# Gate panels of 1024 columns in a seven-product block form, with the sums of weights on GpSimd

**Trace summary.** One profiled execution on the slowest core, in us unless ns is written; L12 is line 12 of the kernel. 1 busy time (PEld: TensorE's weight loads), 2 busy tenths in 40 slices (PEclk: granted clock), 3 DMA queues, 4 the chain that ended last, 5 costly groups with the idle time before them and its releaser, 6 DMA issues.

```text
span 3311.2 us, 39162 instructions
## 1 busy us (share of the span) xinstructions
PE 3293.0 (99%) x15262; PEld 2733.0 (83%) x15262; DVE 1884.9 (57%) x2068; ACT 1511.4 (46%) x1906; POOL 279.0 (8%) x237
## 2 busy tenths in 40 slices
PE   8999999999999999999999999999999999999999
PEld 7888888888888888888888888888888888888887
DVE  5466655555555656555555555575555555555555
ACT  5454445444444444454444445455444444444443
POOL 0111240000000102400000011160000000000000
PEclk9999999999999999999999999999999999999999
DMA  8665555666666655556666675554665666666665
GB/s 296 193 197 165 160 173 164 205 194 193 190 197 204 179 171 159 171 166 188 207 192 189 193 214 172 171 179 141 197 186 189 188 191 192 192 188 191 192 192 167
DMA packets 324279, 619.71 MB, mean 187 GB/s; under 512 B 24960, under 2 KB 29440, under 8 KB 322944
## 3 DMA queue, kind: packets, MB, share of 16 engines
q1 hardware_dynamic: 324096, 617.22, 62.1%
HBM read 609.80 MB, written 7.34 MB: 186 GB/s over the span
## 4 chain that ended last, share of the span: by engine, by line
PE 61%; DVE 0%; issue 0%; ACT 0%; ACTq 0%
PE G L900 57%; PE PT L662 2%; PE PO L773 1%; PE PS L745 1%; PE PS L747 0%; PE G L894 0%; PE PS L800 0%; PE PS L799 0%; PE PO L766 0%; PE PS L821 0%; DVE arena L1194 0%; PE PO L810 0%; ACT w_hi L914 0%; PE PS L822 0%; DVE yz L1260 0%
## 5 line engine op out<-in xcount | busy, mean ns | idle before, releaser
L1166 DVE TENSOR_TENSOR w_lo<-raw,w_hi 128x1024 fp32r<-128x1024 f32 x1132 | 1405.6, 1243 | 1384.7 <-ACT w_hi L914 1363.1
L914 ACT ACTIVATE w_hi<-raw 128x1024 fp32r<-128x1024 f32 x1132 | 1196.5, 1058 | 1688.4 <-PE G L900 1670.8
L900 PE MATMUL G<-w_hi,xh 128*128 128x512 f32 x3200 | 1273.0, 398 | 0.0
L900 PE MATMUL G<-w_hi,xl 128*128 128x512 f32 x3200 | 1249.1, 390 | 0.0
L900 PE MATMUL G<-w_lo,xh 128*128 128x512 f32 x3200 | 1246.7, 390 | 0.0
L900 PEld LDWEIGHTS G<-w_hi,xl 128*128 128x128 f32 x3200 | 601.1, 188 | 128.9
L900 PEld LDWEIGHTS G<-w_hi,xh 128*128 128x128 f32 x3200 | 601.6, 188 | 120.2 <-issue 2.7
L900 PEld LDWEIGHTS G<-w_lo,xh 128*128 128x128 f32 x3200 | 602.2, 188 | 118.9
L900 PE MATMUL G<-w_hi,yh 128*128 128x512 f32 x1304 | 514.9, 395 | 8.7 <-DVE w_lo L1166 8.7
L900 PE MATMUL G<-w_hi,yl 128*128 128x512 f32 x1304 | 509.2, 391 | 0.0
L900 PE MATMUL G<-w_lo,yh 128*128 128x512 f32 x1304 | 508.5, 390 | 0.0
(11 more groups left out here) (163 smaller groups left out, 1370.6 us busy)
## 6 DMA issues: line engine op xcount, KB each, us to landing
raw<-in_w_in SPq DMA_DIRECT2D x624, 512.0 KB, 3.7
raw<-in_w_gate_up SPq DMA_DIRECT2D x176, 512.0 KB, 3.7
raw<-in_w_down SPq DMA_DIRECT2D x88, 512.0 KB, 3.6
raw<-in_w_branch SPq DMA_DIRECT2D x64, 512.0 KB, 3.9
raw<-in_w_out SPq DMA_DIRECT2D x64, 512.0 KB, 4.5
raw<-in_w_mem_kv SPq DMA_DIRECT2D x32, 512.0 KB, 5.7
raw<-in_w_o SPq DMA_DIRECT2D x32, 512.0 KB, 3.7
raw<-in_w_o_dil SPq DMA_DIRECT2D x16, 512.0 KB, 3.7
```

Of the source, the lines that this page charges most:

```text
L900: mm = M.matmul(G[b % 2][:, t, :], a[:, blk.kk + k, tok], w[:, c % RING, j, :], start=(k == 0 and q == 0), stop=(k == blk.kt - 1 and q == 2))
L914: A(ringed(w_hi, blk, c), ringed(raw, blk, c), ACT.Copy).then_inc(hi_done, 1)
L1166: V.tensor_tensor(ringed(w_lo, blk, c), ringed(raw, blk, c), ringed(w_hi, blk, c).bitcast(F32), ALU.subtract).then_inc(lo_done, 1)
```

**Starting point.**

| | before |
|---|---|
| median of 3 (lowest to highest) | 3312.29 us (3312.0 to 3312.94) |
| profiled execution | 3312.98 us, span 3311.2 us |
| PE busy | 3293.0 us (99%) |
| DVE busy | 1884.9 us (57%) |
| ACT busy | 1511.4 us (46%) |
| POOL (GpSimd) busy | 279.0 us (8%) |
| granted TensorE clock | 0.999 |
| DMA | 187 GB/s mean |

**Reference program.**

```python
h = rms_norm(x, norm_g)
u = h @ w_in                               # 256 x 2048 by 2048 x 15944
... gates = split_cols(u)[-1]              # 4 branches x 2048 columns
gate_all = gates.reshape(B, S, N_BRANCH, D_MODEL)
for n, (y, z) in enumerate(((y_a, a_z), (y_b, b_z), (y_c, c_z), (y_m, m_z))):
    branch = y.reshape(B, S, W).astype(dt) * jax.nn.silu(z)
    merged = merged + jax.nn.sigmoid(gate_all[:, :, n]) * (branch @ w_branch[n])
return x + merged @ w_out
```

**Change tried.** For branches c, m and b of the first two layers, two gate blocks become one panel of 1024 columns, followed by its two merge blocks. In a panel a pair of k tiles is a 2 x 2 block of tokens (two token tiles by two k tiles) times a 2 x 2 block of weights (two k tiles by two column halves). For six of the eight pairs (steps 0, 1, 2, 4, 5, 6) the eight block products become seven, in the Winograd form: 21 matmuls in place of 24. Steps 3 and 7 stay with eight. GpSimd forms the sums of weights for each of these steps (`w_sums`), into two buffers, and before the panels the sums of tokens (`x_forms`). The sums are split by ACT and DVE like weights. The partial results lie in all eight PSUM banks; after step 6 ACT copies four out (`stem`), GpSimd adds them across (`cross`), and DVE adds the rest after step 7 (`gather`). In panels and their merges the ring is six long; read-outs then come six units behind the split. Side stages of branches m and b stand four chunks apart, not five, and the transposes of the merged rows stand earlier.

```diff
+WIDE_RING = 6
+WIDE = 2 * NB
+STEPS = KD // 2
+SEVEN = (0, 1, 2, 4, 5, 6)
...
+                if br in WIDE_BRANCHES:
+                    if n % 2 == 0:
+                        out.append(Block(("panel", l, br, n // 2), ("in", l), G0 + BRANCH_ROW[br] * D + n * NB, "x", 0, KD, "panel", WIDE))
+                else:
+                    out.append(Block(("gate", l, br, n), ("in", l), G0 + BRANCH_ROW[br] * D + n * NB, "x", 0, KD, "sigmoid"))
...
+def in_units():
+    units, loads = [], []
+    for b, blk in enumerate(BLOCKS):
+        if blk.kind != "panel":
+            for s in range(blk.chunks):
+                units.append((b, "plain", s, len(loads)))
+                loads.append((b, s))
+            continue
+        for s in range(STEPS):
+            k0 = len(loads)
+            loads += [(b, 2 * s), (b, 2 * s + 1)]
+            if s in SEVEN:
+                units += [(b, "low", s, k0 + 1), (b, "first", s, k0), (b, "sums13", s, None), (b, "sums24", s, None)]
+            else:
+                units += [(b, "row", 2 * s, k0), (b, "row", 2 * s + 1, k0 + 1)]
+    return units, loads
...
+U_SLOT, U_PREV, _n = in_slots([BLOCKS[b].wide and not any(c in range(n, n + RING) for n in FIRST_WIDE.values()) for c, (b, _w, _s, _r) in enumerate(UNITS)], 1)
+R_SLOT, R_PREV, R_COUNT = in_slots([BLOCKS[b].wide for b, _s in LOADS], 2)
...
+R_BEHIND = [max(U_PREV[:c + 1]) for c in range(N_CHUNKS)] + [N_CHUNKS]
+BEHIND = {c: range(max(R_BEHIND[c], 0), R_BEHIND[c + 1]) for c in range(N_CHUNKS)}
...
-                at(end_of("merge", l, "b", n) + 2 + half, "m_feed", l, n, half)
+        for i in range(len(SEVEN)):
+            at(r + 147 + 2 * i, "forms", l, i)
+        e = end_of("merge", l, "b", 2)
+        for i, c in enumerate((e - 1, e, e, e + 1, e + 1, e + 2, e + 3, e + 4)):
+            at(c, "m_feed", l, i // 2, i % 2)
...
+        sums = over("sums", "arena", 0, [P, 2, 4, NB], F32)
+        form_hi = over("form_hi", "arena", 8192, [P, len(SEVEN), 4, P], F32R)
+        form_lo = over("form_lo", "tmp", 0, [P, len(SEVEN), 4, P], F32R)
+        form = [tmp[:, 3072 + 512 * i:3584 + 512 * i].rearrange("p (f t) -> p f t", t=P) for i in range(2)]
+        whole = squares[:, 0:512].rearrange("p (k t) -> p k t", t=T)
+        six, five = tmp[:, 3072:3584], tmp[:, 3584:4096]
...
+            def three(bank, of_h, of_l, c, n, start, stop):
+                cols = slice(n * NB, (n + 1) * NB)
+                M.matmul(bank, of_h, high_of(c)[:, cols], start=start, stop=False)
+                M.matmul(bank, of_h, low_of(c)[:, cols], start=False, stop=False)
+                return M.matmul(bank, of_l, high_of(c)[:, cols], start=False, stop=stop)
+            def by_token(k, t):
+                return xh[:, k, t * P:(t + 1) * P], xl[:, k, t * P:(t + 1) * P]
+            def by_form(s, f):
...
+            def panel(b, blk):
+                l, n = blk.name[1], PANEL_N[b]
+                if n:
+                    pe.wait_ge(x_banks_free, 2 * n)
+                if b == FIRST_PANEL[l]:
+                    turned(pe, PT_OF["tail", "b", l, H - 1])
+                    pe.wait_ge(ps_free, PS_OF["b_qk", l, H - 1] + 1)
+                    pe.wait_ge(y_ready, Y_OF["norm", "b", l, H - 1] + 1)
+                    pe.wait_ge(forms_done, len(SEVEN) * (l + 1))
+                for c in range(blk.first, blk.end):
+                    _b, what, s, _r = UNITS[c]
+                    first, last = s == SEVEN[0], s == SEVEN[-1]
+                    pe.wait_ge(lo_done, c + 1)
+                    if what == "low":
+                        three(PT[0], *by_token(2 * s + 1, 0), c, 0, first, False)
+                        mm = three(PT[1], *by_form(s, 3), c, 1, first, False)
+                    elif what == "first":
+                        if first:
+                            pe.wait_ge(gm_free[0], blk.before[0])
+                        mm = three(G[0][:, 0, :], *by_token(2 * s, 0), c, 0, first, last)
+                    elif what == "sums13":
+                        three(G[0][:, 1, :], *by_form(s, 0), c, 0, first, last)
+                        if first:
+                            pe.wait_ge(gm_free[1], blk.before[1])
+                        mm = three(G[1][:, 0, :], *by_form(s, 2), c, 1, first, last)
+                    elif what == "sums24":
+                        three(G[1][:, 1, :], *by_form(s, 1), c, 0, first, last)
+                        mm = three(PS, *by_token(2 * s + 1, 1), c, 1, first, False)
+                    else:
+                        end = s == KD - 1
+                        for t, banks in enumerate(((PT[0], PT[1]), (PS, PO))):
+                            for h, bank in enumerate(banks):
+                                mm = three(bank, *by_token(s, t), c, h, bank is PO and c == FIRST_ROW[b], end)
+                    mm.then_inc(mm_done, 1)
+                    between(c)
...
+            def stem(b):
+                _, l, br, m = BLOCKS[b].name
+                act.wait_ge(mm_done, SUMS_UNIT[b, SEVEN[-1]] + 1)
+                if b == FIRST_PANEL[l]:
+                    freed(act, b - 1)
+                    act.wait_ge(forms_done, len(SEVEN) * (l + 1))
+                else:
+                    act.wait_ge(merge_done, MERGE_N[BLOCKS[b - 1].name] + 1)
+                A(sig_wide[:, 0, 0:NB], G[0][:, 0, :], ACT.Copy)
+                A(five, G[0][:, 1, :], ACT.Copy).then_inc(gm_free[0], 1)
+                A(sig_wide[:, 1, 0:NB], G[1][:, 0, :], ACT.Copy)
+                A(six, G[1][:, 1, :], ACT.Copy).then_inc(gm_free[1], 1)
+            def wide_sigmoid(b):
+                by = scale_of(b)
+                act.wait_ge(x_banks_free, 2 * PANEL_N[b] + 2)
+                for t in range(TT):
+                    last = A(sig_wide[:, t, :], sig_wide[:, t, :], ACT.Sigmoid, scale=by[:, t:t + 1])
+                last.then_inc(wide_sig, 1)
...
+            for c in range(N_CHUNKS):
+                if c < KD // CK:
+                    mem_high(c)
+                split(c)
+                if c == 10:
+                    act.wait_ge(pars_in, 16)
+                    act.wait_ge(lb_shifted, 1)
+                    for l in range(DEPTH):
+                        last = A(le[l], par("lb", l), ACT.Exp)
+                    last.then_inc(lb_exp, 1)
+                for e in BEHIND[c]:
+                    ended = ENDS.get(e)
                     later = ended is not None and BLOCKS[ended].kind == "bias"
                     if ended is not None and not later:
                         read_out(ended)
-                    if c >= RING:
-                        between(c - RING)
+                    if e in STEM_ENDS:
+                        stem(STEM_ENDS[e])
+                    if e - 1 in ENDS and BLOCKS[ENDS[e - 1]].kind == "panel":
+                        wide_sigmoid(ENDS[e - 1])
+                    between(e)
...
+            def split(c):
+                dve.wait_ge(hi_done, c + 1)
+                if U_PREV[c] >= 0:
+                    dve.wait_ge(mm_done, U_PREV[c] + 1)
+                n = size_of(c)
+                V.tensor_tensor(low_of(c)[:, 0:n], source_of(c), high_of(c)[:, 0:n].bitcast(F32), ALU.subtract).then_inc(lo_done, 1)
+            def gather(b):
+                pn = PANEL_N[b]
+                dve.wait_ge(mm_done, BLOCKS[b].end)
+                dve.wait_ge(crossed, pn + 1)
+                for t in range(TT):
+                    both = X[:, 2 * t:2 * t + 2, :].rearrange("p a n -> p (a n)")
+                    V.tensor_tensor(sig_wide[:, t, :], both, sig_wide[:, t, :], ALU.add).then_inc(x_banks_free, 1)
...
-                        V.tensor_tensor(sig[:], g, sig[:], ALU.mult).then_inc(gm_free[b % 2], 1)
+                        V.tensor_tensor(by, g, by, ALU.mult).then_inc(gm_free[blk.g], 1)
                         freed(dve, b)
-                        V.tensor_tensor(dst, sig[:], dst, ALU.add).then_inc(merge_done, 1)
+                        V.tensor_tensor(dst, by, dst, ALU.add).then_inc(merge_done, 1)
...
+            def x_forms(l, i):
+                k, n = 2 * SEVEN[i], FORM_N["forms", l, i]
+                if n >= 2:
+                    pool.wait_ge(forms_done, n - 1)
+                if n:
+                    pool.wait_ge(forms_ready, n)
+                link(V.tensor_tensor(whole, xh[:, k:k + 2, :].bitcast(F32), xl[:, k:k + 2, :].bitcast(F32), ALU.add))
+                a11, a21, a12, a22 = (whole[:, j, t * P:(t + 1) * P] for j in range(2) for t in range(TT))
+                f = form[i % 2]
+                link(V.tensor_tensor(f[:, 0, :], a21, a22, ALU.add))
+                V.tensor_tensor(f[:, 2, :], a11, a21, ALU.subtract)
+                link(V.tensor_tensor(f[:, 1, :], f[:, 0, :], a11, ALU.subtract))
+                V.tensor_tensor(f[:, 3, :], a12, f[:, 1, :], ALU.subtract).then_inc(forms_ready, 1)
+            def w_sums(b, s):
+                n = SUMS_N[b, s]
+                r = UNITS[SUMS_UNIT[b, s] - 2][3]
+                for k in (r, r + 1):
```

(188 more changed lines are left out.)

100 lines of the change are left out of this document (65 added, 35 removed).

**Outcome.** Slower: a run takes 5.9% more time than it did.

| | before | after |
|---|---|---|
| median (lowest to highest), 4 runs each | 3312.14 us (3311.86 to 3312.94) | 3507.59 us (3506.22 to 3514.06) |
| ratio after to before, 95% interval | | 1.0594 (1.0575 to 1.0612) |
| span of the profiled execution | 3311.2 us | 3504.4 us |
| PE busy | 3293.0 us (99%) | 3328.2 us (95%) |
| DVE busy | 1884.9 us (57%) | 2276.5 us (65%) |

A forecast was written before the change was run, and what follows sets the result against it. The prediction took TensorE to set the pace where the change acts, with the turns between panels not fitting. It summed 3312 - 49 (fewer matmuls) + 45 (turns) + 16 (panel starts and ends) to about 3322 us, range 3282 to 3350 us.

The forecast's parts named there:

- within a panel the rows of steps 3 and 7 about make this up: Inside a panel: the two steps without sums offset the added split and GpSimd work of the seven-product steps; nothing added.
- The turn from panel to panel: Between panels: copies, sums across and next sums free both G buffers 4 to 5 us late, ten turns, 45 us.
- The saving of 49 us: TensorE in the panels: 18 of 192 matmuls dropped, 4.1 us a panel, 49 us over twelve panels.
- Start and end of the panels: Each layer: last token sums wait on branch b, transposes on last merges; about 8 us a layer, 16 us.
- The other side: At the turns: faster GpSimd subtracts have next sums ready, turns cost nothing, about 3279 us; chance of faster 0.38.

**Why the prediction was wrong.**

The forecast was slower, at 3322 us with a range of 3282 to 3350 us; the kernel took 3507.59 us. The direction was right, since the turns and the ends of the panels did cost more than the saving, but the size was far off: what made it was not among the terms. (The terms of the forecast, 3312 - 49 + 45 + 16, add up to 3324 us; the slip of 2 us changes nothing.)

**The main cause.** While GpSimd reads SBUF, it and VectorE's instructions with two operands in SBUF take turns, instruction by instruction. With the sums of weights on GpSimd two splits of 1024 columns took 4.6 us in a row, where one takes 1.23 us undisturbed, and a panel with its merges took 67.7 us against 54.4 us for what it replaced. With GpSimd kept busy by fills of the same buffers, which read nothing, splits were back at 1.23 us, a panel took 56.1 us and the kernel 3367.17 us: 140 of the 195 us went with that reading, the clock that came back with it included. The product with one operand in PSUM stayed at 1.21 us beside GpSimd's sums. The Trainium skill says the same in "SBUF — State Buffer", section "SBUF: two separate sides": the pair of ports that VectorE and GpSimd share is an exclusive lock, held for a whole instruction, and a VectorE operation with two SBUF inputs contends only against a GpSimd operation that reads. The product with one operand in PSUM and the splits beside fills agree with that rule.

**The step that failed: "within a panel the rows of steps 3 and 7 about make this up".** The forecast gave each of the six steps with sums 4.3 us of VectorE and 4.5 us of GpSimd against 4.8 us of TensorE, said that the two engines hinder each other, and let the two steps without sums make good the loss, so that inside a panel nothing was added. It had the numbers, a split of 1.86 us beside GpSimd and a sum of 512 columns of 2.29 us, but took them for a partial slowing of two engines that go on side by side. They are waits, as the trace of the kernel before showed already:

```profile
475.27 1.80 DVE L1166 TENSOR_TENSOR w_lo<-raw,w_hi 128x1024 fp32r<-128x1024 f32 x1 [0.52 <-ACT w_hi L914]
```

This split began while a sum of GpSimd ran (474.68 to 475.99 us) and ended 1.08 us after it; the next sum, of 2.29 us, began at 475.95 us and ended 1.17 us after the split. Each waited for the other and then took about its own time.

If the two take turns, their times add. VectorE was busy for 42.5 us of a panel when the sums had 8 columns (212.36 us in five panels), of which the gather and the two products that read PSUM, 4.8 us, don't count: 38 us. GpSimd's sums are, from undisturbed rows, six steps of 1.90 + 1.31 + 1.31 us and four sums across of 1.31 us: 32 us. Together that is 70 us, an estimate made after the result, against the measured 67.7 us and the 50 us that 222 matmuls at 0.227 us need. In the changed kernel's trace VectorE was busy for 60.5 of the 67.7 us, so it was held up for 18.0 us a panel; the rest of GpSimd's 32 us would lie beside the 4.8 us of PSUM reads and VectorE's 7.2 us of idle time, which comes to 30.0 us. With 70 us a panel the forecast would have been 3312 + 12 x (70 - 54.4) + 16, some 3515 us.

**The turn from panel to panel.** The forecast was that the G buffers come free 4 to 5 us late, since four copies (2.5 us), four sums across (6 us) and the next panel's first sums (5 us) stand in a chain. The place was right, and the chain took about that long (2.0, 6.6 and 6.0 us at the first turn, 661.91 to 676.72 us), but TensorE waited 8.1 us a turn there. Between VectorE's two products that free G stand two splits, and these took 5.12 us beside GpSimd's sums. With GpSimd's reads for the sums of weights taken out they took 1.82 us and the wait was 3.9 us; with sums of 8 columns it was 2.7 us, so the time of the next panel's sums by itself was worth 1.2 us. But turn-taking is not the only way to a long turn: with the sums on VectorE, where they stand between the same two products, it was 7.3 us. What counts is how late VectorE comes to the second product.

**What the clock added was not in the forecast.** Around these waits the granted clock fell to 0.50, and matmuls after them started 0.43 us apart in place of 0.23; over five panels the mean was 0.90. With the reads taken out, and so shorter waits, it was 0.99. Counted from the starts in the timeline, 78 matmuls of the five panels of the first layer came some 0.43 us after the one before, 15.4 us more than at 0.227 us: 3.1 us a panel, and 0.6 us with the reads taken out (16 matmuls). So about 3 of the 13.3 us that a panel lost were spent at the lower clock; how much of them TensorE would have waited instead at the higher one was not run. The Trainium skill has that effect in "TensorE: Matmul & The Clock Gate", section "HAM oscillation — how this bites in real kernels": a matmul loop that waits too long between its bursts starts the next burst at half rate; the trace agrees, with 0.50 from 684 to 692 us.

**The saving of 49 us, by 18 matmuls fewer in each of twelve panels.** With sums of 8 columns, and so hardly any work for them on GpSimd, a panel took 54.8 us, as much as before (54.4 us). The matmuls are fewer, but the turn still waits 2.7 us, and matmuls in panels start 0.229 us apart (median), not 0.227. So in this order of work the form gains nothing even where its sums are almost free.

**Start and end of the panels.** Forecast at 8 us a layer, they cost about 17: 13.7 us ahead of the panels and 3 us behind. Of that, TensorE waits 7.7 us a layer on the score matmuls of branch m, whose heads stand four chunks apart now and wait for the row sums of the head before (15.4 us in six waits, in every variant run). The trace shows the wait; putting the heads five apart again was not run.

**The other side.** The forecast's way to a faster kernel was that plain subtracts on GpSimd run faster than the rows showed. A sum of 512 columns did take 1.29 to 1.31 us where nothing stood in its way, as the rows had said.

**What to carry to other kernels.**

Before work goes from VectorE to GpSimd, look whether VectorE's busy instructions have both operands in SBUF and whether GpSimd's new work reads SBUF: here the two engines' times then added, and the move could pay only as far as VectorE stood idle. Here it was better to leave 2.6 us of sums on VectorE (3430.70 us) than to give GpSimd 4.5 us of them (3507.59 us), though neither paid. An instruction whose time beside another engine is about its own and the other's may be waiting and not slowed; see in the timeline whether it ends its own time after the other's end, and if so, add the times. And fewer matmuls were worth nothing here as long as the chain that hands over the accumulators left TensorE waiting at each turn.

**What the runs showed of the hardware.**

- A subtract of 128 x 512 on VectorE, 0.69 us alone, took 1.79 to 2.18 us on average in the changed kernel (four groups by tile), about its own time and that of a GpSimd sum (1.31 us): short as it is, it waits for a whole GpSimd instruction.
- Fills on GpSimd (0.95 us for 1024 columns, 1.81 us for 2048) left VectorE's splits at 1.23 us.
- For sums of two SBUF operands GpSimd needs 1.90 us (1024 columns) and 1.31 us (512), VectorE 1.22 and 0.69 us. The Trainium skill, "GPSIMD Engine Reference", section "Engine selection", gives about a factor of two for two inputs; here it is 1.6 to 1.9.
